# Summing the squares of an MLP's last group on VectorE, with one product of ones in place of eight

## The edit

VectorE adds the squares of a chunk into the chunk's first tile, one at a time, two tiles behind the one that it adds to x. TensorE then makes one product of ones with the sum. In chunk 2 (second MLP) the last tile's square isn't added, but gets a product of its own.

```diff
@@ TensorE, tail_sums(c)
                         if c == 0:
                             pe.wait_ge(up_taken.sem, at(up_taken, 6, NG - 1, 0, 6))
-                        for k in range(KD):
-                            pe.wait_ge(squares_ready.sem, squares_ready.at(NW + KD * c + k + 1))
-                            mm = nc.tensor.matmul(PS[:, c, 0:TC], ones, SQT[:, KD * c + k, :], start=(k == 0), stop=(k == KD - 1))
+                        pe.wait_ge(squares_added.sem, squares_added.at((KD - 1) * (NC + c + 1) - (c == 2)))
+                        mm = nc.tensor.matmul(PS[:, c, 0:TC], ones, SQT[:, KD * c, :], start=True, stop=(c < 2))
+                        if c == 2:
+                            pe.wait_ge(squares_ready.sem, squares_ready.at(NW + KD * NC))
+                            mm = nc.tensor.matmul(PS[:, c, 0:TC], ones, SQT[:, KD * NC - 1, :], start=False, stop=True)
                         mm.then_inc(squares_summed.sem, 1)
@@ VectorE
+                    def tail_add(q):
+                        c, k = q // KD, q % KD
+                        if c < TAIL and 1 <= k < KD - (c == 2):
+                            n = (KD - 1) * (NC + c) + k - 1
+                            dve.wait_ge(squares_ready.sem, squares_ready.at(NW + q + 1))
+                            dve.wait_ge(squares_added.sem, squares_added.at(n))
+                            x = SQT[:, KD * c, :]
+                            nc.vector.tensor_tensor(x, x, SQT[:, q, :], ALU.add).then_inc(squares_added.sem, 1)
@@ VectorE, sums(g, i)
                             if g == NG - 2 and j in (9, 12):
                                 unit(j // 3 - 1, NG - 1, 0, j // 3 - 1)
+                            if g == NG - 1 and j >= 2:
+                                tail_add(j - 2)
                             if g == NG - 1 and j in (13, 22):
                                 tail_mean(j // 9 - 1)
@@ VectorE, end
                     if l == 1:
+                        tail_add(3 * KD - 2)
                         tail_mean(2)
@@ semaphore totals
-            squares_added.close((KD - 1) * NC)
+            squares_added.close((KD - 1) * (NC + TAIL) - (TAIL == 3))
```

## What the kernel has to compute

```python
def rmsnorm(x, g):
    xf = x.astype(jnp.float32)
    y = xf * lax.rsqrt(jnp.mean(xf * xf, axis=-1, keepdims=True) + RMS_EPS)
    return (y * g.astype(jnp.float32)).astype(x.dtype)

def sqrelu_mlp(h, w1, w2):
    return jnp.square(jax.nn.relu(h @ w1)) @ w2

for l in range(DEPTH):
    ...
    xs = xs + g2_s[:, None, :] * sqrelu_mlp(modulate(xs, norm_ffn[l], sh2_s, sc2_s), w_ff1[l], w_ff2[l])
```

## Baseline

| | before |
|---|---|
| time, median of 3 runs | 3358.68 us (3357.12 to 3359.14) |
| the profiled execution's own time | 3353.39 us |
| its span in the profile | 3351.6 us |
| granted TensorE clock, mean | 0.971 |
| TensorE busy (PE) | 3181.9 us, 95% |
| VectorE busy (DVE) | 1986.7 us, 59% |
| ScalarE busy (ACT) | 1047.7 us, 31% |
| GpSimd busy (POOL) | 601.1 us, 18% |

### Its profile

One profiled execution on the slowest core, in us unless ns is written; L12 is line 12 of the kernel. 1 busy time (PEld: TensorE's weight loads), 2 busy tenths in 40 slices (PEclk: granted clock), 3 DMA queues, 4 the chain that ended last, 5 costly groups with the idle time before them and its releaser, 6 DMA issues. The chain is left out here.

```text
span 3351.6 us, 48819 instructions
## 1 busy us (share of the span) xinstructions
PE 3181.9 (95%) x18820; PEld 2944.8 (88%) x18820; DVE 1986.7 (59%) x3339; ACT 1047.7 (31%) x2110; POOL 601.1 (18%) x596
## 2 busy tenths in 40 slices
PE   6998999989799999999999799999989999999997
PEld 5665888976699999999999688888889999999996
DVE  5996663569768445545545775654475545545545
ACT  2213553557654211211111332222342221111112
POOL 0013111125343110110110013222231110110111
PEclk7999999989899999999999899999999999999998
DMA  6660121153532111111111212221341111111111
GB/s 256 240 249 32 52 63 53 63 152 73 217 114 88 38 45 44 38 44 44 38 44 32 86 55 70 62 65 51 99 139 38 38 45 44 38 44 44 38 44 63
DMA packets 162155, 258.02 MB, mean 77 GB/s; under 512 B 19820, under 2 KB 135764, under 8 KB 156876
## 3 DMA queue, kind: packets, MB, share of 16 engines
q1 hardware_dynamic: 161996, 255.86, 23.1%
HBM read 231.67 MB, written 24.15 MB: 76 GB/s over the span
## 5 line engine op out<-in xcount | busy, mean ns | idle before, releaser
L1990 PE MATMUL PS<-Y,WH 128*128 128x384 f32 x3072 | 781.6, 335 | 3.1 <-issue 3.1
L1990 PE MATMUL PS<-AHL,WH 128*128 128x384 f32 x3072 | 780.7, 334 | 0.1
L2409 DVE SCALAR_TENSOR_TENSOR XT<-PS,MOD,XT 128x384 f32<-128x384 f32 (+2 forms) x1024 | 493.7, 513 | 228.1 <-PE PS L1990 225.7
L1990 PEld LDWEIGHTS PS<-Y,WH 128*128 128x128 f32 x3072 | 555.7, 188 | 4.5 <-issue 4.2
L1990 PEld LDWEIGHTS PS<-AHL,WH 128*128 128x128 f32 x3072 | 554.5, 188 | 1.8 <-DVE XT L2409 0.7
L1990 PE MATMUL PS<-Y,WL 128*128 128x384 f32 x1536 | 513.7, 334 | 0.0
L1990 PE MATMUL PS<-AHL,WL 128*128 128x384 f32 x1536 | 513.1, 334 | 0.0
L2388 DVE TENSOR_TENSOR AHL<-SQ,AHL 128x384 fp32r<-128x384 f32 x192 | 165.3, 861 | 424.1 <-ACT AHL L2105 424.1
L2309 POOL TENSOR_TENSOR SQ<-RT 128x384 f32<-128x384 f32 x192 | 178.8, 932 | 1322.4 <-ACT RT L2100 1303.0
L2094 ACT ACTIVATE WH<-WU 128x1024 fp32r<-128x1024 f32 x128 | 135.5, 1059 | 730.1 <-DMA WU<-in_wff 730.1
L1990 PEld LDWEIGHTS PS<-Y,WL 128*128 128x128 f32 x1536 | 288.9, 188 | 0.0
(11 more groups left out here) (387 smaller groups left out, 5038.8 us busy)
## 6 DMA issues: line engine op xcount, KB each, us to landing
WU<-in_wff SPq DMA_DIRECT2D x128, 512.0 KB, 3.7
XT<-in_wmod SPq DMA_DIRECT2D x13, 2048.0 KB, 10.0
F<-in_wmod SPq DMA_DIRECT2D x9, 2048.0 KB, 8.4
OWR<-in_wslots SPq DMA_DIRECT2D x24, 768.0 KB, 4.4
PW<-in_wslots SPq DMA_DIRECT2D x24, 512.0 KB, 4.4
OWOR<-in_wslots SPq DMA_DIRECT2D x24, 512.0 KB, 3.6
conv_wu<-in_wslots SPq DMA_DIRECT2D x20, 512.0 KB, 4.6
EB<-cum_rows SPq DMA_DIRECT2D x36, 256.0 KB, 4.2
```

Source lines behind the costliest of these rows:

```text
L1990: mm = nc.tensor.matmul(out, wt(w), x, start=(n == 0 and i == 0), stop=(n == len(terms) - 1 and i == 2))
L2409: ins = nc.vector.scalar_tensor_tensor(out=x, in0=PS[:, 3 + j % 4, a - c * TC:e - c * TC], scalar=MOD[:, l, 40 + b, cond:cond + 1], in1=x, ...
```

## Expected

TensorE bounds each MLP's last group before the change, VectorE after it. Gains of 6.4 us in the first MLP and about 4.4 us in the second sum to 10.8 us, minus a little for waits: 3348.5 us, range 3344 to 3354.

## Timing with the edit

The kernel needs nearly the same time, 0.44% less.

| | before | after |
|---|---|---|
| median of 5 runs | 3358.68 us (3353.3 to 3360.11) | 3342.63 us (3337.77 to 3342.93) |
| ratio of the times, 95% interval | | 0.9956 (0.9945 to 0.9968) |
| the profiled execution's own time | 3353.39 us | 3341.73 us |
| its span | 3351.6 us | 3339.9 us |

The change made the kernel faster: the medians lie 16.1 us apart, and the ratio puts the gain at 14.8 us (10.7 to 18.5 us of 3358.68). The two spans lie only 11.7 us apart; why is told under the first experiment.

A forecast was written before the change was run, and what follows sets the result against it.

The forecast's parts named there:

- TensorE's 22.6 us of removed work: Last group of each MLP: five stretches of products of ones shrink, taking 22.6 us of work off TensorE, not all gained.
- VectorE's queue of adds, sums and reciprocals: Last groups: VectorE becomes the limit, with 14 and 20 adds and two reciprocals of 2.55 us in its queue.
- 4.65 us was counted: Each of the first four stretches of products of ones was to lose 4.65 us of TensorE work.
- 4.0 us were counted for the very last sum: The last stretch, in the second MLP, keeps two products of ones and was to lose 4.0 us.
- An add of 0.55 us, slower beside GpSimd: VectorE's adds: 0.55 us each, and 0.3 us more on each of five beside GpSimd's scaling of the first chunk.
- The first MLP, 6.4 us forecast: First MLP's last group: last tile taken 31.2 us after the first, against 37.7 us; 6.4 us passed to the next layer.
- the pace of VectorE: Last groups: a tile with its add takes VectorE 1.1 us, 1.3 us in the first chunk, against TensorE's 1.04 us.
- The second MLP, 4.4 us forecast: Second MLP's last group: about 4.4 us gained, after slower adds beside GpSimd and work behind the last square.
- an add and two products behind the last square: End of the second MLP's last group: one add and two products stand behind the last square, lowering its gain.
- The last two products: Second MLP's last sum: two products of ones remain, at 0.67 us each.
- The strongest rival: Every add takes 0.95 us or more, VectorE's queue grows 13.6 us and eats the gain: 3361 us; slower given 0.03.
- the allowance for waits: Whole kernel: a little taken off the 10.8 us sum of both MLPs' gains for waits.

The follow-up runs named there:

- the first experiment: The kernel before run once more with no edit, as a control: 3354.26 us against 3356.65 us for its other runs, ratio 0.9996 (0.9987 to 1.0006).

## Looking back

### Why the direction was right and the size too small

The main cause of the measured outcome: in the last group of each MLP TensorE stopped making down tiles for 5.3 us at each sum of squares, and VectorE stood idle for up to 5.59 us. With one product of ones per chunk (two for the very last) those stops shrink, VectorE fills the time with the adds, and the group is over earlier. The first MLP's last group, up to the next layer's norm, fell from 38.07 to 30.90 us (7.2 us), the second's, up to the end of the kernel, from 58.86 to 52.99 us (5.9 us), together 13.0 us. With the change in only the first or only the second MLP the kernel took 0.9981 and 0.9978 of the time before, and only that MLP's stretch moved.

Point by point:

- **The engine that limits, and the price of the adds.** The forecast held that TensorE's 22.6 us of removed work would come back only in part, as VectorE's queue of adds, sums and reciprocals becomes the limit. The direction is right: 13.0 us arrived. With the 34 adds left out (so that most squares weren't summed) the stretches were 29.07 and 49.84 us, another 1.8 and 3.15 us shorter, and each 9.0 us below before: 4.5 us for each of two stops, where 4.65 us was counted. In that kernel TensorE waited for nobody up to its product for chunk 1, so the reciprocals by themselves cost nothing; with the adds TensorE waited 0.51 and 1.07 us for VectorE in the first MLP. So the adds are the price in both stretches. The other 4.6 us of the 22.6 us were never on the way to the end: 4.0 us were counted for the very last sum, which comes behind what the end waits for (see the second MLP), and four times 0.15 us were counted too much.
- **An add of 0.55 us, slower beside GpSimd.** Right. 34 adds had a median of 0.548 us; the five beside GpSimd's scaling took 0.82, 1.27, 0.84, 0.84 and 0.82 us, 1.84 us more in all where 1.5 us was put in. (The 0.95 us that the forecast called a subtraction's median beside GpSimd is the median of all 192 subtractions.) The GPSIMD Engine Reference of the Trainium skill (section Specifications) says that GpSimd's SBUF interfaces are shared with VectorE, with contention for VectorE instructions with two SBUF inputs. The trace agrees: 0.55 us alone, 0.82 us and more beside GpSimd, while sums with an input in PSUM stayed at 0.60 us.
- **The first MLP, 6.4 us forecast, 7.2 us measured.** The mis-sized term, here and in the second MLP, is the pace of VectorE: a tile with its add was put at 1.1 us (1.3 us in the first chunk) and took 0.99 us (1.12 us). The records overlap: 0.61 and 0.55 us of duration fit into 0.99 us from start to start, since the next instruction starts before the record of the last one ends. Over 5 tiles of the first kind and 9 of the second that is 1.9 us at most, by an estimate, of which waits for TensorE hide a part; the group's last tile was done 30.5 us after the first, against 31.2 us in the forecast and 37.7 us before.
- **The second MLP, 4.4 us forecast, 5.9 us measured.** This is the step that failed: the forecast had the path to the end wrong. It took 1.5 us for slow adds, and some 0.5 us for an add and two products behind the last square, off the 6.4 us, as if the end hung on the last chunk. It hangs on chunk 1 instead. Its store of 1536 KB is issued when GpSimd and ScalarE have scaled it, the store of chunk 2 queues behind it, and in all seven kernels traced the end came 10.61 to 10.74 us after that issue, whether chunk 2's scaling ended 0.1 us after it (scaling cut short), 2.4 us (before) or 2.9 us (changed). In the changed kernel the DMA engines' busy share is 1.02 from 3330.40 to 3336.00 us. With the last scaling cut to 4 columns, which had chunk 2 ready 3.1 us earlier, the end moved by 0.37 us. So what counts is when chunk 1 is scaled. Its reciprocal started 34.67 us after the group's first tile before and 29.09 us after the change, 5.6 us of the 5.9 us; the other 0.3 us are GpSimd's scaling of chunk 1 behind it, 7.98 in place of 8.30 us.

  Of the 1.5 us by which the forecast was short here, this path makes some 0.8 us (the 0.5 us charged to the last chunk, and the 0.3 us). The rest is the pace of VectorE once more: the same reciprocal came 7.2 us earlier in the first MLP, so slow adds took 1.6 us of it in the second, about what was put in.
- **The last two products.** Put at 0.67 us each, they held VectorE up far longer: from the end of the last add, at 3320.1 us, to VectorE's start on the sum, at 3323.14 us, it is 3.0 us. TensorE had been idle for 5.65 us:

```profile
3320.18 1.65 PE L2016 MATMUL PS<-tail_squares,CO 128*128 128x384 f32 x2 [5.65 <-DVE tail_squares L2408]
3321.61 1.49 PE L2019 MATMUL PS<-tail_squares,CO 128*128 128x384 f32 x2
```

  By the table of windows of the changed kernel (columns: window; its length; busy us of PE, PEld, DVE, ACT and POOL; granted clock; DMA share; GB/s) the granted clock stood at 0.50, the 1.2 GHz level, where it had been 1.00 while the old products ran:

```profile
3314.50:3320.10 5.60, 0.02 (x1) 0.00 (x0) 5.46 (x7) 3.09 (x7) 2.81 (x3) 0.84 0.00 0
3320.10:3323.20 3.10, 2.93 (x4) 1.17 (x4) 0.08 (x2) 1.60 (x3) 2.65 (x3) 0.50 0.60 219
```

  TensorE: Matmul & The Clock Gate, of the Trainium skill (section What's actually happening), says that the default state is throttled and that activity releases the throttle; the trace agrees. With the adds left out the same two products ran at a granted clock of 1.00 and took 0.91 us each, in place of 1.65 and 1.49 us. The lower clock cost chunk 2 some 1.6 us, by an estimate (2.92 us for the two, against 1.33 us for two of eight in a row), and the kernel nothing that was seen, as chunk 2 wasn't what the end waited for.
- **The strongest rival**, that slow adds of 0.95 us or more eat the gain, didn't come about: only one of 34 adds took more than 0.95 us.
- **The measured 16.1 us between the medians** hold scatter as well, and the forecast's miss does too. The kernel before, run again unchanged, had a median of 3354.26 us where its other runs had 3356.65 us, and its two traces differ by 2.6 us between the two MLPs, where nothing was changed. The traces show 13.0 us of the change, and 3358.68 us less 13.0 us is 3345.7 us, inside the forecast's 3344 to 3354 us. The median of 3342.63 us lies 5.9 us below the forecast: 2.2 us are the two stretches (13.0 against 10.8 us), 0.6 us the allowance for waits, and some 3.0 us stand in neither stretch. Where these 3.0 us come from was not shown; the interval of the gain (10.7 to 18.5 us) doesn't need a cause for them.

### What to carry to other kernels

Taking work off the engine that limits a stretch pays up to the point where the next engine's queue limits it; walk that queue item by item, by the distance from start to start and not by the durations of the records, which overlap. When several transfers end a kernel, find the first one from which the DMA engines stay busy to the end: what makes it ready is what sets the time, and the last chunk's chain may matter less. The chain of waits of the kernel before ended with VectorE's last scaling; with that scaling ended 3.1 us earlier in the changed kernel, the end moved by 0.37 us.

### What the runs showed of the hardware

- TensorE's granted clock went from 1.00 to 0.50 around an idle time of 5.65 us, and two products of ones (four matmuls and their weight loads) then held the next step up for 3.0 us. At a clock of 1.00 such a product took 0.91 us by itself, and eight in a row 5.32 us.
- VectorE's two-input work in SBUF and GpSimd's slow each other: eight scalings on VectorE took 5.24 us with 1.65 us of GpSimd's work beside them and 6.41 us with 3.35 us of it; eight on GpSimd took 7.76 us without VectorE's adds and 9.60 us with them. With a reciprocal left out VectorE's scaling started 1.4 us earlier, and GpSimd's of chunk 1 took 8.29 us in place of 7.98.
- Two stores of 1536 KB, the second issued 0.6 to 2.9 us behind the first, ended 10.6 to 10.7 us after the first one's issue.
